# A low rank in four column groups, and four changes of order, in a two-block transformer kernel

**Profile.** The page is one execution under the profiler, slowest core; times in us unless marked ns, Lnnn a source line. Parts: engine busy times, 40 slices in busy tenths (PEclk is TensorE's granted clock), DMA queues, the critical chain, the costliest instruction groups (busy, mean ns, idle before and its releaser), DMA issues.

```text
span 1509.0 us, 23592 instructions
## 1 busy us (share of the span) xinstructions
PE 1385.7 (92%) x10393; PEld 1152.7 (76%) x10393; DVE 788.9 (52%) x1109; ACT 594.8 (39%) x743; POOL 14.7 (1%) x32
## 2 busy tenths in 40 slices
PE   8999999998678767767899999999999999999998
PEld 7797899855233433433689899999999989999986
DVE  6656767511011101110688887666457687865653
ACT  4464455411000100000546855443344586544443
POOL 0000000000000000000010000000001000000000
PEclk9999999999888989888999999999999999999999
DMA  9553257899999999999864435555536434555640
GB/s 312 179 172 112 90 190 281 339 419 426 426 427 426 428 426 427 426 427 424 301 195 161 155 126 191 187 180 196 213 122 196 168 113 167 169 182 179 225 183 28
DMA packets 117310, 377.08 MB, mean 250 GB/s; under 512 B 8167, under 2 KB 53527, under 8 KB 104663
## 3 DMA queue, kind: packets, MB, share of 16 engines
q1 hardware_dynamic: 115783, 371.47, 64.4%
q0 software_dynamic: 1424, 4.08, 1.0%
HBM read 372.37 MB, written 1.06 MB: 247 GB/s over the span
## 4 chain that ended last, share of the span: by engine, by line
PE 73%; DMA 18%; DVE 4%; ACT 3%; issue 1%; SPq 0%; POOL 0%; ACTq 0%; DVEq 0%; POOLq 0%
PE bank L652 34%; DMA ring<-in_w_exp_up 11%; PE bank L910 5%; PE bank L704 4%; PE bank L674 4%; PE bank L1281 4%; PE bank L1275 4%; PE bank L1083 4%; DMA tail_hn<-in_w_exp_up 3%; DMA SZ<-in_w_exp_up 3%; PE bank L1113 3%; PE bank L1036 2%; DVE parts L1822 1%; PE bank L1100 1%; PE bank L801 1%
## 5 line engine op out<-in xcount | busy, mean ns | idle before, releaser
L1822 DVE TENSOR_TENSOR parts<-ring,parts 128x2048 fp32r<-128x2048 f32 x155 | 349.7, 2287 | 98.6 <-ACT parts L1371 97.3
L652 PE MATMUL bank<-hnr,parts 128*128 128x256 f32 x2784 | 339.4, 284 | 0.0
L652 PEld LDWEIGHTS bank<-hnr,parts 128*128 128x128 f32 x2784 | 336.3, 193 | 2.7 <-issue 2.5
L1371 ACT ACTIVATE parts<-ring 128x2048 fp32r<-128x2048 f32 x152 | 282.3, 1904 | 98.8 <-PE bank L1281 29.2
L652 PE MATMUL bank<-SKr,parts 128*128 128x256 f32 x1824 | 227.0, 285 | 0.9 <-DVE parts L1822 0.9
L652 PEld LDWEIGHTS bank<-SKr,parts 128*128 128x128 f32 x1824 | 220.9, 192 | 3.7 <-DVE parts L1822 1.9
L1083 PE MATMUL bank<-ring,TMP 128*32 128x512 f32 x576 | 87.7, 764 | 47.6 <-DMA ring<-in_w_exp_up 47.6
L2219 DVE COPY KV<-bank 128x256 f32<-128x256 f32 x16 | 6.8, 425 | 218.7 <-PE bank L1063 218.7
L1083 PEld LDWEIGHTS bank<-ring,TMP 128*32 128x32 f32 x576 | 22.6, 135 | 105.2 <-issue 91.6
L1547 ACT ACTIVATE TMP<-bank 128x512 f32<-128x512 f32 x15 | 9.0, 597 | 158.8 <-PE bank L1036 158.8
L1551 ACT ACTIVATE SQ<-bank 128x512 f32<-128x512 f32 x16 | 16.9, 1059 | 136.7 <-PE bank L1083 136.7
(11 more groups left out here) (384 smaller groups left out, 1873.8 us busy)
## 6 DMA issues: line engine op xcount, KB each, us to landing
ring<-in_w_in SPq DMA_DIRECT2D x60, 1024.0 KB, 7.3
ring<-in_w_ffn_in SPq DMA_DIRECT2D x44, 1024.0 KB, 7.3
ring<-in_w_exp_gate SPq DMA_DIRECT2D x18, 2048.0 KB, 38.7
ring<-in_w_exp_up SPq DMA_DIRECT2D x18, 2048.0 KB, 43.3
ring<-in_w_exp_down SPq DMA_DIRECT2D x18, 2048.0 KB, 38.5
ring<-in_w_ffn_out SPq DMA_DIRECT2D x20, 1024.0 KB, 6.6
G<-in_w_exp_gate SPq DMA_DIRECT2D x7, 2048.0 KB, 40.0
SZ<-in_w_exp_up SPq DMA_DIRECT2D x7, 2048.0 KB, 43.4
```

The lines of the kernel that those rows point to most:

```text
L652: m = mm(b(name)[:, T * half:T * half + T], part(chunk, ws)[:, k, P * mt:P * mt + P], src[xs][:, k, :], start=k == 0 and i == 0, stop=k == ...
L1371: A(parts[:, 2 * (r % 2), 2048 * i:2048 * i + 2048], ring[:, CHUNK[chunk][0], 2048 * i:2048 * i + 2048], ACT.Copy).then_inc(high_made, 1)
L1822: v.tensor_tensor(parts[:, 2 * (r % 2) + 1, at], ring[:, CHUNK[chunk][0], at], parts[:, 2 * (r % 2), at].bitcast(F32), ALU.subtract).then_ ...
```

**Starting point.**

| what | value |
|---|---|
| median of 3 runs | 1513.07 us (1512.51 to 1513.91) |
| profiled execution: its time, its span | 1510.83 us, 1509.0 us |
| TensorE matmul busy | 1385.7 us (92%) |
| VectorE busy | 788.9 us (52%) |
| ScalarE busy | 594.8 us (39%) |
| chain that ended last | TensorE 73%, DMA 18%, VectorE 4%, ScalarE 3% |
| one half of a low part on VectorE (128x2048) | 2287 ns, mean of 155 |

**Reference program.**

```python
# first block, mixer
q_g, k_g, v_g, r_g, a_lr, q_m, k_m, v_m, z_g, z_m = jnp.split(proj, SPLIT_POINTS, axis=-1)   # a_lr: 16 columns
log_a = jax.nn.log_sigmoid((a_lr @ w_alpha_up + b_alpha).astype(jnp.float32)) / GLA_TAU
...
merged = jax.nn.sigmoid(z_g) * (o_g @ w_proj_gla) + jax.nn.sigmoid(z_m) * (o_m @ w_proj_moba)
# first block, experts: each token goes to two experts of 32
hid = jax.nn.silu(xb @ w_gate[e]) * (xb @ w_up[e])
# both layers of the second block
dq = apply_rope(dq.reshape(b, s, 2 * DIFF_HEADS, DIFF_HEAD_DIM), cos, sin)
dk = apply_rope(dk.reshape(b, s, 2 * DIFF_HEADS, DIFF_HEAD_DIM), cos, sin)
```

**Patch.** Five things change. (1) The 16 columns of `walr` become 32 per chunk of features, with zeros behind the 16, and the eight chunks are multiplied two each into four groups of 32 partitions; `wau` stands four times, 32 partitions apart, over zeros, so that the next product adds the four groups up. VectorE zeroes the space first, and three more small loads are issued. (2) In the head loop the first half of each gate tile goes ahead of the head's turn, and the second half stays behind the scores. (3) In both layers of the second block VectorE takes the second half of the keys ahead of the queries' rotation, and makes both low parts of `sq` after both key rotations. (4) The ranks go ahead of the residual copies of tiles 3 and 4, and those of 5 and 6 go into the first pair of experts. (5) The filler matmuls of the last pair are three instead of five.

```diff
-        g += [f"mt_{h}"]
+        g += [("zg2", "zg3", "zm0", "zm1", "zm2", "zm3")[h - 2], f"mt_{h}"]
         if h + 2 < 8:
             g += [f"ms{h + 2}"]
-        g += [("zg2", "zg3", "zm0", "zm1", "zm2", "zm3")[h - 2]]
...
-        walr, wau = view(cb, 0, KT, 16), cb[0:16, 128:384]
+        walr, wau = view(cb, 0, KT, 32), cb[:, 256:512]
...
-        alr = cb[0:16, 708:964]
+        alr = cb[:, 836:1092]
...
-                        sp.dma_start(wau, a["w_alpha_up"][0]).then_inc(small_in, 16)
+                        for c in range(4):
+                            sp.dma_start(wau[32 * c:32 * c + 16], a["w_alpha_up"][0]).then_inc(small_in, 16)
...
-            for k in range(KT):
-                m = mm(b("alr")[0:16, 0:T], walr[:, k, :], hn[:, k, :], start=k == 0, stop=k == KT - 1)
+            for k in range(2):
+                for c in range(4):
+                    m = mm(b("alr")[32 * c:32 * c + 32, 0:T], walr[:, 2 * c + k, :], hn[:, 2 * c + k, :], start=k == 0, stop=k == 1)
...
             for h in range(2, 8):
+                chunk, name = ("zg1", "zm0", "zm1")[(h - 2) // 2], ("zg2", "zg3", "zm0", "zm1", "zm2", "zm3")[h - 2]
+                split_tile(chunk, hn_parts, name, 2 * (h % 2))
                 pe.wait_ge(prob_ready, h + 1)
                 causal_turn(f"mt_{h}", prob[h % 2])
                 if h + 2 < 8:
                     causal_scores(f"ms{h + 2}", qm, km, h + 2)
-                group_f(("zg1", "zm0", "zm1")[(h - 2) // 2], ("zg2", "zg3", "zm0", "zm1", "zm2", "zm3")[h - 2], h % 2)
+                split_tile(chunk, hn_parts, name, 2 * (h % 2) + 1)
                 moba_out(h)
...
-                start_from_residual(range(j, j + 1))
-            start_from_residual(range(4, 5))
+                if j < 3:
+                    start_from_residual(range(j, j + 1))
             pe.wait_ge(mask_ready, 1)
...
             fin(m, "rank")
-            start_from_residual(range(5, 7))
+            start_from_residual(range(3, 5))
...
                 if last:
-                    filler(0, 5, ones, xres[:, 0:2, :])
+                    filler(0, 3, ones, xres[:, 0:2, :])
...
-                            start_from_residual(range(7, 8))
+                            start_from_residual(range(5, 8))
...
+            v.memset(cb[:, 0:512], 0.0).then_inc(low_rank_blank, 1)
...
-            freed(v.tensor_copy(alr, b("alr")[0:16, 0:T]), "alr")
+            freed(v.tensor_copy(alr, b("alr")[:, 0:T]), "alr")
...
                 take_scaled("dk0" + x, two(dk, 0), by_attn)
+                take_scaled("dk1" + x, two(dk, 1), by_attn)
                 dve.wait_ge(turned_in["dq"], 64 * (l + 1))
                 rotate(dq, dq_turned, 0)
                 rotate(dq, dq_turned, 1)
-                take_scaled("dk1" + x, two(dk, 1), by_attn)
                 dve.wait_ge(turned_in["dk0"], 64 * (l + 1))
                 rotate(dk, dk_turned, 0)
-                low("sq" + x, [0])
                 dve.wait_ge(turned_in["dk1"], 64 * (l + 1))
                 rotate(dk, dk_turned, 1)
-                low("sq" + x, [1])
+                low("sq" + x)
```

More of the change, by code:

```diff
@@ L300, in build @@
         second_parts = (view(Gr, 4096, 4, T), view(Gr, 3072, 4, T))
-        walr, wau = view(cb, 0, KT, 16), cb[0:16, 128:384]
-        wr, brow = view(cb, 384, KT, 36), cb[:, 672:708]
-        alr = cb[0:16, 708:964]
+        walr, wau = view(cb, 0, KT, 32), cb[:, 256:512]
+        wr, brow = view(cb, 512, KT, 36), cb[:, 800:836]
+        alr = cb[:, 836:1092]
         za, t1, bcum, dmid = (view(SZ, 512 * i, 2, T) for i in range(4))
@@ L391, in build @@
         y_gained, y_first, y_second = sem("y_gained"), sem("y_first_half"), sem("y_second_half")
-        still = sem("filler_ready")
+        still, low_rank_blank = sem("filler_ready"), sem("low_rank_blank")
         turned_in = {n: sem(n + "_turned_in") for n in ("dq", "dk0", "dk1")}
@@ L481, in _ @@
                     if name == "qk":
-                        sp.dma_start(walr, w_in[:, 1536:1552].rearrange("(k p) n -> p k n", p=P)).then_inc(small_in, 16)
-                        sp.dma_start(wau, a["w_alpha_up"][0]).then_inc(small_in, 16)
+                        sp.wait_ge(low_rank_blank, 1)
+                        sp.dma_start(walr[:, :, 0:16], w_in[:, 1536:1552].rearrange("(k p) n -> p k n", p=P)).then_inc(small_in, 16)
+                        for c in range(4):
+                            sp.dma_start(wau[32 * c:32 * c + 16], a["w_alpha_up"][0]).then_inc(small_in, 16)
                     if name == "vm":
@@ L767, in _ @@
             split_f("qk", hn_parts, ["qk0", "qk1"], hn_fresh("n_mix"))
-            pe.wait_ge(small_in, 32)
+            pe.wait_ge(small_in, 80)
             room(pe, "alr")
-            for k in range(KT):
-                m = mm(b("alr")[0:16, 0:T], walr[:, k, :], hn[:, k, :], start=k == 0, stop=k == KT - 1)
+            for k in range(2):
+                for c in range(4):
+                    m = mm(b("alr")[32 * c:32 * c + 32, 0:T], walr[:, 2 * c + k, :], hn[:, 2 * c + k, :], start=k == 0, stop=k == 1)
             fin(m, "alr")
```

**Predicted.** TensorE was taken to bound the kernel where four of five edits act, with experts waiting for weights. 1.4 + 1.8 + 0.4 + 0.5 + 0.7 = 4.8 us less gave 1508.3 us, range 1505.8 to 1511.6 us.

**Effect.** Change in run time: -0.33%.

The changed kernel took 1509.2 us (median of 8 runs, 1505.0 to 1510.83) against 1513.49 us of the kernel before on the same chip (8 runs, 1511.26 to 1517.25). The ratio is 0.9967, with a 95% interval of 0.9955 to 0.9979: 5.0 us less, between 3.2 and 6.8 us.

The account below looks back on a forecast made before the run.

Parts of the forecast that it names:

- Low rank: Low rank ahead of the products of v: nine matmul records of 2.11 us become eight of about 0.7 us; minus 1.4 us.
- Turns: Head loop: half gate products ahead of turns can hide 3.7 us of waits for probabilities; only 1.8 us counted.
- Ranks and filler: Rank matmul starts behind residual copies, minus 0.4 us; last expert pair's filler loses four of ten records, minus 0.5 us.
- Second keys: Second block: layer 0's 1.4 us wait for rotated keys goes, later low parts give half back; minus 0.7 us, layer 1 nothing.
- What is gained ahead of the experts reaches the end: Everything ahead of the experts reaches the end one for one, as the expert weight stream restarts after the first pair.
- The rival: Head loop: six turns each 1 us later add 6 us, giving 1516.1 us; slower by over 0.2% had 0.06.

**Why the prediction was right in the sum and wrong in its terms.**

The forecast was 4.8 us less and 1508.3 us; measured were 5.0 us less (3.2 to 6.8) and 1509.2 us. **The main cause is the low rank in four column groups together with the half gate product ahead of each turn: a kernel with these two edits alone took 6.4 us less than the kernel before (4.4 to 8.5).** Two terms were too small, the terms of the ranks and the filler together had the wrong sign, and these errors offset each other: that the sum came out so close is luck.

- **Low rank, forecast 1.4 us less: the mechanism was right, the term was mis-sized.** With the low rank's four column groups as the only edit the kernel took 3.2 us less (1.5 to 4.8). The prediction took "2.11 us, nine records" for the whole low rank, but that row came from a window of the timeline that began in its middle; in a wider window it is 16 records, two for each of the eight matmuls, and 3.63 us. In four column groups it is still 16 records and not eight, and they take 1.00 us up to the next product instead of 3.55, or 62 ns each instead of 222. The following product, over 128 rows instead of 16, gave another 0.4 us. The Trainium skill, "TensorEngine Tiling (Array Packing)", section "Theoretical Speedup", gives up to four times for a dimension of at most 32; this case's trace agrees with 3.55 us against 1.00 us, 3.6 times.
- **Turns, forecast 1.8 us less: the waits were right, the clock was missing.** TensorE's waits in the head loop went from 3.7 to 1.94 us, and they are where the prediction put them, at the gate tiles zm0 and zm1, for the low parts that VectorE makes of their weights. But the new order of the head loop alone made the kernel 3.9 us faster (2.6 to 5.3). Behind the first turn's wait of 2.1 us the granted clock had fallen, to 0.67 on average from 150 to 155 us in the trace of the kernel before, between the full level of 2.4 GHz and the half level of 1.2 GHz, and the next gate product took 7.1 to 8.3 us instead of 6.0. With the half gate product in the place of the wait the clock stays at 1.00. That the wait does it was tested by filling it with two matmuls whose products aren't used: the gate product then took 6.00 us at a clock of 1.00, and the kernel 0.9 us less (2.4 less to 0.6 more). The fall and its absence are shown by the traces. Its price is not settled: the filled wait makes the old loop 0.7 to 2.3 us shorter, the new order makes it 1.0 to 2.5 us shorter than the shorter waits alone would, and the times' intervals hold all of this.
- **Ranks and filler, forecast 0.4 and 0.5 us less: wrong together.** With the ranks ahead of two residual copies and the filler cut, and nothing else, the kernel took 1.5 us more (0.2 to 3.0). The prediction had the ranks held up by the copies; that depends on the execution. In two traces with the old order the ranks waited 0.85 and 0.96 us for the mask instead, and there was nothing to gain; in the pair of before and changed kernel they gained 0.1 us. The copies moved into the first pair of experts cost 0.4 us. The prediction had the filler's cut limited by the last expert weights, but TensorE does not wait for them in the last pair: its down products run longer behind the shorter filler, 5.07 and 5.34 us instead of 3.64, at a granted clock of 0.66, and this leaves 0.2 us of the cut in one pair of traces and 0.05 us in the other. In the one trace of this kernel the loss came after that, in longer waits for the rotated keys in both layers of the second block, 3.2 us instead of 1.4. Whether the edits cause them stays open.
- **Second keys, forecast 0.7 us less: not settled.** With VectorE's new order in the second block alone the kernel took 1.2 us less (2.7 less to 0.3 more). The prediction had half of the 1.4 us given back. The wait for the rotated keys did go, but waits of 1.01 and 0.45 us for the low parts of sq came, so that the stage was no shorter in the trace (25.4 against 25.2 us). In layer 1, where the prediction expected nothing, the changed kernel waited another 0.29 and 0.45 us.
- **What is gained ahead of the experts reaches the end: borne out within 2 us.** In the traces of all eight kernels the ranks start between 286.5 and 294.7 us, and the experts end 443.0 to 445.0 us later. A lead of less than 2 us can't be followed through them in a single pair of traces.
- **The rival, a head loop with each turn 1 us late and 1516.1 us:** it did not come. The low parts cost 1.94 us in two places and not in six.

Of the losses that the traces of the kernel before and of the changed kernel show on the way, 1.5 us ahead of the head loop are not of the change: three kernels that keep the old order of the head loop have the same longer stretch there (24.1 us from the transposed keys to the sums for the head norms, against 22.6 us in the other traces), while the granted clock is low (down to 0.74 over 5 us, and 0.66 in the changed kernel).

**What to carry to other kernels.**

A wait of two microseconds in front of TensorE can cost as much again behind it: look at the next large product's duration, not at the wait alone, and put useful work into the gap. A row of a timeline that stands at the edge of its window is a piece; count its records against the code before it becomes a term of a sum. Where two changes of a few microseconds are to be told apart and executions differ by as much, compare the same stage in several traces: here a loop of 53.7 us in three traces against 56.4 to 57.9 us in four said more than the spans. A list of waits has no places in time: look a wait up in the timeline before you put it down to a stage.

**What the runs showed of the hardware.**

The clock also falls without a wait. A window of the changed kernel ahead of the head loop (its us, busy us of TensorE's matmul and weight load, VectorE, ScalarE, GpSimd, granted clock, DMA share, GB/s):

```profile
130.00:135.00 5.00, 5.00 (x30) 4.79 (x29) 0.69 (x1) 0.00 (x0) 0.00 (x0) 0.66 0.92 320
```

TensorE is busy all 5.00 us and the granted clock is 0.66. The 32 matmuls of 64 columns each just before took 3.39 us; the half gate product that follows them takes 4.65 us, and 3.13 us elsewhere. In other traces the same stretch runs at 1.00 after the same work, so this fall comes in some executions and not in others, and why isn't shown.

Two executions of the same instructions up to the second block, the kernel before and the one with the second keys alone, end the experts at 735.1 and 739.7 us. Of these 4.6 us, 1.6 us lie ahead of the sums for the head norms, 1.5 us in the head loop and 2.0 us between the first gather and the experts' end, while 0.5 us come back in between.
